# Hybrid attention encoder on eight cores: the second layer's output projection as three fp32r products, and five waits reordered or made finer

## The chip, the cores and the metric

One Trainium2 chip; the kernel runs on 8 cores at once. Every core computes the last 128 rows of its own window of 1024 rows and reads all weights, so the cores don't exchange anything. The metric is the device time of the slowest core, in microseconds.

## The reference

Two layers (DEPTH 2), D_MODEL 1024, 1024 rows. Mixer A has 8 heads with a relative-position bias and looks back 8 chunks of 64 rows; mixer B has 8 query heads, 2 key/value heads, rotary positions and a sink, and looks back one chunk.

```python
for l in range(DEPTH):
    h = rmsnorm(x, norm_g[l])
    proj = jnp.einsum('bsd,de->bse', h, w_in[l])
    qa, ka, va, za, qb, kb, vb, zb, ga, gb = jnp.split(proj, split_idx, axis=-1)
    ya = attention_A(qa, ka, va, rel_bias[l]);  yb = attention_B(rope(qb), rope(kb), vb, sinks[l])
    ya = jnp.einsum('bse,ed->bsd', ya * jax.nn.silu(za), w_a_out[l])
    yb = jnp.einsum('bse,ed->bsd', yb * jax.nn.silu(zb), w_b_out[l])
    merged = jax.nn.sigmoid(ga) * ya + jax.nn.sigmoid(gb) * yb
    x = x + jnp.einsum('bsd,de->bse', merged, w_out[l])
return rmsnorm(x, final_g)
```

(The names attention_A and attention_B stand for two functions of the reference.)

## The kernel before

**Number parts.** Most products of layer 0 are made from two fp32r parts of each operand: hi is a Copy to fp32r (ScalarE, or GpSimd for some weights), lo is the subtraction raw - hi (VectorE or GpSimd), and `mm3` (lines 1075 to 1078) issues three products, hi*hi, hi*lo and lo*hi, into one PSUM group. Where a product is done on raw F32 operands there is one `pe.matmul`, which the trace shows as two matmul instructions. Before the change the second layer's one-tile products are of that kind: queries, z, gates (line 1126, "whole" blocks), branch products (line 1451) and the output projection (line 1440).

**Order.** Each engine has one program written out by hand, and the engines meet only in semaphores. `steps(l)` walks the attention units of a layer. In step s TensorE does the scores of unit s (`qk`), some pieces of the input projection (`FILL`), the transposes of unit s-2 (`tr`, line 1211) and the value products of unit s-3 (`av`, line 1224). ScalarE does the exponentials, the evacuations (`evac_hi`), the hi parts of the turned probabilities (`p_hi`, line 1583). VectorE does the maxima (line 1937), reciprocals, `evac_lo`, the low parts `p_lo` (line 1965) and the output additions `y_add` (line 1974). GpSimd makes the bias sums (line 953), the scaling of probabilities (line 982) and low parts of weights (line 920). SyncE issues all loads, in one order, each behind its own wait.

**Query pieces of layer 0** (kind "Q"): ScalarE does four Copies (lines 1510 and 1511, for u = 0 and 1) and then raises `pj_hi`; VectorE waits for `pj_hi` and does four subtractions (lines 1869 and 1870).

**Weight blocks kB and vB of layer 0** (numbers 12 and 13): both hi parts are made in step 25, both low parts in step 26 on VectorE (line 1847); mixer B's key and value pieces start in step 28.

**Gate stage of layer 0** (after the attention): for each pair i = 1 to 7 TensorE does products X11, S2, the branch B product, X12, S3, S1, X22, S4. `first_product(i)` (ScalarE, line 1682) copies the X11 product to p1, which X12's product waits for; u2, u3, c22, c21, c12 are VectorE sums (lines 2115, 2120, 2125, 2129, 2135) that cut the quarters of a gate out of the products; X22's product waits for u3. s2 and s4 (lines 2102, 2109) build operand sums of the next pair; `gated_a`, `both`, `merged_lo` (lines 2142, 2159, 2167) merge gates and branches.

**The tail**, layer 1 after its attention, for the one remaining tile of 128 rows. TensorE waits for all gate rows (`g2_out`), then does eight branch products in BRANCH_ORDER, (chunk c, branch br) = (0,0), (1,0), (0,1), (1,1), (2,0), (2,1), (3,0), (3,1), 4 matmuls of 128x256 each. VectorE multiplies each with its gate (line 2258) and adds the two branches (line 2263), which counts three `mm_done` per c. TensorE turns merged chunk c with two transposes (line 1428), ScalarE copies it with scale 0.5 to `mg[1]` (line 1771), and the output projection makes four rows f of 256 columns from eight chunks k each (line 1440). VectorE adds row f to the residual (line 2271), multiplies with the final gain (line 2277); ScalarE sums squares of the first three (line 1470), GpSimd adds them up (lines 1067, 1069), VectorE takes the last square sum (line 2275), GpSimd the inverse root (line 1071), and the two halves are scaled and stored.

The weights of the output projection are blocks OUT1 to OUT1+7, two for each row. Blocks 0 to 3 go to `wx_raw` and are loaded from step 12 on, blocks 4 to 7 go to `w_raw` slots 6, 7, 4, 5 and are loaded after `steps(1)`, each when the gate block that held its slot has been used.

## Time and profile before

| | |
|---|---|
| timed runs | 725.36 and 726.25 us, median 725.81 |
| profiled execution | 726.62 us |
| its span (slowest core, 5) | 724.6 us; the cores 721.7 to 724.6 |
| granted TensorE clock, mean of a core | 0.997 to 0.999 |
| busy: TensorE, VectorE, ScalarE, GpSimd | 710.7, 461.0, 330.3, 337.6 us |

"Busy" of TensorE includes the time in which a matmul drains, so it says that matmuls lie close together, not that they run at their peak. Lines in the rows are those of the kernel before. A row of the timeline or of the chain starts with its start in us from the span's start, then its length in us; xN merges N instructions. "[0.72 <-DVE pt L1965]" is idle time of the engine ahead of the instruction and what ended it. "issue" in the chain is time in which the engine waited for nothing that the profile shows. 128x1024 is partitions by elements.

### The profile page before, as it was taken

What the parts mean: (1) busy time and instruction counts of PE and PEld (TensorE: products, weight loads), DVE (VectorE), ACT (ScalarE), POOL (GpSimd) and SP (SyncE); (2) the same over time, 40 slices, a digit from 0 to 9 for tenths busy, and PEclk for the clock granted to TensorE, in tenths of its full rate; (3) what the DMA queues carried; (4) which work ended last, traced back from release to release, by engine and by line L of the source; (5) the groups of instructions that cost most, each with busy time, mean ns of one, the idle gap of its engine ahead of it and who ended that gap; (6) DMA issues with size and microseconds to landing.
All of it is one profiled execution on the core that took longest, in us unless ns stands there. A gap on an engine that the chain in (4) does not pass through costs nothing.

```text
span 724.6 us, 12566 instructions; the slowest of 8 cores (721.7 to 724.6 us)
## 1 busy us (share of the span) xinstructions
PE 710.7 (98%) x4686; PEld 676.1 (93%) x4686; DVE 461.0 (64%) x1013; ACT 330.3 (46%) x772; POOL 337.6 (47%) x328
## 2 busy tenths in 40 slices
PE   8999999999999999999999999999999999999996
PEld 6999999999999999999999999998888899989885
DVE  4864776676878887766998878784154335663322
ACT  4634775665655554546354444453212225443201
POOL 2525776654687357844544443341686026331000
PEclk9999999999999999999999999999999999999999
DMA  8433315312112231121203222336314044596770
GB/s 258 134 124 111 105 49 142 100 30 77 48 24 81 70 117 60 59 59 60 88 32 114 73 74 74 110 138 205 138 64 153 1 149 167 189 313 232 251 242 30
DMA packets 27230, 82.32 MB, mean 114 GB/s; under 512 B 4097, under 2 KB 4993, under 8 KB 27170
## 3 DMA queue, kind: packets, MB, share of 16 engines
q1 hardware_dynamic: 27170, 81.52, 34.6%
q8 instruction: 38, 0.62, 0.4%
q14 instruction: 22, 0.18, 0.1%
HBM read 79.76 MB, written 5.82 MB: 118 GB/s over the span
## 4 chain that ended last, share of the span: by engine, by line
PE 84%; DVE 7%; issue 4%; ACT 3%; DMA 1%; POOL 1%; POOLq 0%; SPq 0%; DVEq 0%; ACTq 0%
PE acc L1076 20%; PE acc L1078 20%; PE acc L1077 20%; PE acc L1126 6%; PE acc L1224 2%; PE acc L1211 2%; PE acc L1451 2%; PE acc L1089 2%; DVE pt L1965 1%; PE acc L1440 1%; PE acc L1186 1%; PE acc L1187 1%; PE acc L1199 1%; DVE s L1937 1%; PE acc L1152 1%
## 5 line engine op out<-in xcount | busy, mean ns | idle before, releaser
L1076 PE MATMUL acc<-hTb,w_hi 128*128 128x320 f32 x352 | 109.5, 311 | 0.0
L1078 PE MATMUL acc<-hTb,w_lo 128*128 128x320 f32 x352 | 108.8, 309 | 0.0
L1077 PE MATMUL acc<-hTb,w_hi 128*128 128x320 f32 x352 | 108.8, 309 | 0.0
L920 POOL TENSOR_TENSOR w_lo<-w_raw,w_hi 128x1024 fp32r<-128x1024 f32 x36 | 91.1, 2530 | 15.5 <-ACT w_hi L1477 13.3
L982 POOL TENSOR_SCALAR s<-s,small 128x640 f32<-128x640 f32 (+1 forms) x48 | 37.5, 782 | 84.7 <-DVE small L1953 84.6
L953 POOL TENSOR_TENSOR bm<-bias,pad_f 128x640 f32<-128x640 f32 (+1 forms) x48 | 74.2, 1546 | 0.9
L1566 ACT ACTIVATE s<-s,small 128x640 f32<-128x640 f32 (+1 forms) x48 | 39.0, 812 | 61.1 <-DVE small L1937 60.9
L1077 PEld LDWEIGHTS acc<-hTb,w_hi 128*128 128x128 f32 x352 | 66.2, 188 | 0.2
L1076 PE MATMUL acc<-w_hi,hTb 128*128 128x256 f32 (+1 forms) x216 | 66.4, 307 | 0.0
L1076 PEld LDWEIGHTS acc<-hTb,w_hi 128*128 128x128 f32 x352 | 66.2, 188 | 0.2
L1078 PEld LDWEIGHTS acc<-hTb,w_lo 128*128 128x128 f32 x352 | 66.1, 188 | 0.0
L1078 PE MATMUL acc<-w_hi,hTb 128*128 128x256 f32 (+1 forms) x216 | 65.4, 303 | 0.0
L1077 PE MATMUL acc<-w_lo,hTb 128*128 128x256 f32 (+1 forms) x216 | 65.3, 302 | 0.0
L1965 DVE TENSOR_TENSOR pt<-acc,pt 128x384 fp32r<-128x384 f32 (+2 forms) x88 | 41.0, 504 | 35.7 <-ACT pt L1583 35.6
L1026 POOL TENSOR_TENSOR ring_lo<-ring_raw,ring_hi 128x512 fp32r<-128x512 f32 x16 | 25.8, 1618 | 76.6 <-ACT ring_hi L1603 76.6
L1583 ACT ACTIVATE pt<-acc 128x384 fp32r<-128x384 f32 (+2 forms) x88 | 35.4, 449 | 35.2 <-PE acc L1211 34.9
L914 POOL TENSOR_SCALAR w_hi<-w_raw 128x1024 fp32r<-128x1024 f32 x26 | 27.3, 1050 | 43.9 <-DMA w_raw<-weights 43.9
L1078 PEld LDWEIGHTS acc<-w_hi,hTb 128*128 128x128 f32 x216 | 41.2, 191 | 1.6
L1077 PEld LDWEIGHTS acc<-w_lo,hTb 128*128 128x128 f32 x216 | 41.2, 191 | 1.6
L1076 PEld LDWEIGHTS acc<-w_hi,hTb 128*128 128x128 f32 x216 | 41.2, 191 | 1.5
L1937 DVE CUSTOM_DVE_ANT_0 s<-acc,bm 128x640 f32<-128x640 f32 (+1 forms) x48 | 38.1, 794 | 4.2 <-PE acc L1187 3.1
L1126 PE MATMUL acc<-w_raw,h 128*128 128x256 f32 x176 | 39.9, 380 | 0.0
(291 smaller groups left out, 2035.0 us busy)
## 6 DMA issues: line engine op xcount, KB each, us to landing
w_raw<-weights SPq DMA_DIRECT2D x72, 512.0 KB, 5.4
pair_raw<-weights SPq DMA_DIRECT2D x14, 512.0 KB, 5.4
wy_raw<-weights SPq DMA_DIRECT2D x12, 512.0 KB, 7.8
bias<-bias_dram SPq DMA_DIRECT2D x16, 320.0 KB, 4.5
xt<-x SPq DMA_DIRECT2D x8, 512.0 KB, 11.6
ring_raw<-weights SPq DMA_DIRECT2D x16, 256.0 KB, 3.1
wo_raw<-weights SPq DMA_DIRECT2D x6, 512.0 KB, 7.9
bias_dram<-ext_dram SPq DMA_DIRECT2D x1, 2560.0 KB
```

The lines of the kernel that those rows point to most:

```text
L914: pool.tensor_scalar(hi, raw, 1.0, 1.0, ALU.mult, ALU.mult).then_inc(hi_pool, 1)
L920: pool.tensor_tensor(lo, raw, hi.bitcast(F32), ALU.subtract).then_inc(lo_pool, 1)
L953: pool.tensor_tensor(bm_of(t)[:, 0:w], bias[head(t) % BIAS_BUFS][:, SW - w:SW], pad_f[:, k0:k0 + w], ALU.add).then_inc(bm_done, 1)
L982: pool.tensor_scalar(s, s, rinv[:, i, 0:1], 1.0, ALU.mult, ALU.mult).then_inc(pr_done, 1)
L1076: pe.matmul(dst, stat[0], mov[0], start=first, stop=False, skip_group_check=read_between)
L1077: pe.matmul(dst, stat[0], mov[1], start=False, stop=False, skip_group_check=read_between)
L1078: return pe.matmul(dst, stat[1], mov[0], start=False, stop=last, skip_group_check=read_between)
L1126: mm = pe.matmul(bank(n)[:, 0:256], h7[:, k, :], whole_pair(x.blocks[0], k), start=k == 0, stop=k == KC - 1)
L1566: act.activation(s, s, ACT.Exp, bias=nmax[:, i, 0:1], scale=-1.0, accum_out=esum[:, i, 0:1]).then_inc(ex_done, 1)
L1583: act.activation(dst, src, copy).then_inc(ph_done, 1)
L1937: dve.tensor_tensor_reduce(s_of(t)[:, 0:w], scores_psum(t), bm_of(t)[:, 0:w], -SCALE, 3e38, ALU.add, ALU.min, nmax[:, i, 0:1]).then_inc(mx ...
L1965: dve.tensor_tensor(lo, src, hi.bitcast(F32), ALU.subtract).then_inc(pl_done, 1)
```

## The change

1. **Output projection of layer 1 in parts.** Each of the 32 matmuls on raw F32 becomes an `mm3`. ScalarE makes the hi part of each weight block (`out_hi`, 128x1024): blocks 0 to 3 after `steps(1)`, 4 and 5 after the first row Copy, 6 after the third, 7 after the fourth. VectorE makes the low parts (`out_lo`) between its merges: blocks 0 and 1 after merge (0,0), 2 after (1,0), 3 after chunk 1, 4 and 5 after the last row part, 6 and 7 after the residual of row 0. The merged rows get a low part too (`row_lo`, 128x256, VectorE), and TensorE waits for `mg_l` where it waited for `mg_h`. New buffers: `wx_hi` over the keys of layer 1; low parts lie over the raw ones. The order on TensorE becomes: row 0 chunks 0 to 3, last transposes, row 0 chunks 4 and 5, row 1 chunks 0 to 5, then chunks 6 and 7 of rows 0 and 1, then rows 2 and 3.
2. **TensorE's wait for `g2_out`** moves from before the first branch product to before (1,1), the fourth.
3. **Query pieces of layer 0:** a semaphore `q_hi` after the first two Copies lets VectorE start the first two subtractions; before the other two it waits for `pj_hi`.
4. **vB's low part** (block 13) is made one step later.
5. **Gate stage, i = 7:** ScalarE's `first_product(7)` moves ahead of Tanh c12(6), the hi part of S4(7) and the first merged Copy.
6. **Gate stage, i = 6:** VectorE's s4(7) moves behind u3(6).

The diff, without the declarations of semaphores:

```diff
 STAGE_NO, ROPE_NO = rank(STAGED), rank(("KV", "QB"))
-KV_NO, G2_NO, Z2_NO = rank(("KV",)), rank(("G2",)), rank(("Z2",))
+KV_NO, G2_NO, Z2_NO, Q_NO = rank(("KV",)), rank(("G2",)), rank(("Z2",)), rank(("Q",))
...
     for n in some:
-        LOW_AT[0].setdefault(s + (n in IN_A), []).append(n)
+        LOW_AT[0].setdefault(s + (n in IN_A) + (n == W[0, "vB", 0]), []).append(n)
 LATE1 = W[1, "ab", 0]
...
         wx_raw = at("wx_raw", [P, 4, KC, P], F32, 156)
+        wx = [at("wx_hi", [P, 4, KC, P], F32R, 40), at("wx_lo", [P, 4, KC, P], F32R, 156)]
         xt = at("xt", [P, ST, D], F32, 156)
...
         mg = [[at("mg0_hi", [P, KC, NB], F32R, 40), at("mg0_lo", [P, KC, NB], F32R, 88)],
-              at("mg1", [P, KC, P], F32, 144)]
+              [at("mg1_hi", [P, KC, P], F32R, 144), at("mg1_lo", [P, KC, P], F32R, 148)]]
         gate = [at(f"gate{i}", [P, NB], F32, 188 + 2.5 * i) for i in range(2)]
...
             return (wx_raw, wo_raw, wy_raw)[s // 4 - SLOTS // 4][:, s % 4:s % 4 + 2, k, :]
+
+        def out_parts(n):
+
+            s = slot(n)
+            if s < SLOTS:
+                return w_raw[:, s], w_hi[:, s], w_lo[:, s]
+            return [w[:, s - SLOTS] for w in (wx_raw, *wx)]
+
+        def out_pair(n, k):
+
+            s = slot(n)
+            if s < SLOTS:
+                return [w[:, s:s + 2, k, :] for w in (w_hi, w_lo)]
+            return [w[:, s - SLOTS:s - SLOTS + 2, k, :] for w in wx]
...
             pe.wait_ge(y_done, END[1])
-            pe.wait_ge(g2_out, len(G2))
...
                 if c >= 2:
-                    pe.wait_ge(mg_h, 2 * KC + c - 1)
+                    pe.wait_ge(mg_l, 2 * KC + c - 1)
                 for i in range(2):
...
                 if chunks[0] == 0:
-                    pe.wait_ge(*landed(n))
-                    pe.wait_ge(*landed(n + 1))
+                    pe.wait_ge(wo_l, 2 * f + 2)
                     if f >= 2:
...
                 for k in chunks:
-                    pe.wait_ge(mg_h, 2 * KC + k // 2 + 1)
-                    mm = pe.matmul(o_psum(1, f)[:, 0:256], mg[1][:, k, :], whole_pair(n, k), start=k == 0, stop=k == KC - 1)
+                    pe.wait_ge(mg_l, 2 * KC + k // 2 + 1)
+                    mm = mm3(o_psum(1, f)[:, 0:256], [v[:, k, :] for v in mg[1]], out_pair(n, k), k == 0, k == KC - 1, True)
                 return mm
...
                     pe.wait_ge(mm_done, 3 * (c - 2) + br + 1)
+                if (c, br) == (1, 1):
+                    pe.wait_ge(g2_out, len(G2))
                 for k in range(4):
...
             merge_transposes(3)
-            out_row(0, range(4, KC)).then_inc(o_done, 1)
-            for f in range(1, 4):
+            out_row(0, range(4, 6))
+            out_row(1, range(6))
+            for f in range(2):
+                out_row(f, range(6, KC)).then_inc(o_done, 1)
+            for f in range(2, 4):
                 out_row(f, range(KC)).then_inc(o_done, 1)
...
                         ins = act.activation(q[rows_of(1 - u), 1, cols], ps[rows_of(u), 0:320], copy)
+                        if u == 0:
+                            ins.then_inc(q_hi, 1)
                 elif x.kind == "KV":
...
             for i in PAIRS:
+                if i == 7:
+                    first_product(i)
                 if i > 1:
...
                 merged_hi(i - 1, 0)
-                first_product(i)
+                if i < 7:
+                    first_product(i)
                 if i < 6:
...
+            def out_hi(i):
+                raw, hi, _ = out_parts(OUT1 + i)
+                act.wait_ge(*landed(OUT1 + i))
+                act.activation(hi, raw, copy).then_inc(wo_h, 1)
+
+            for i in range(4):
+                out_hi(i)
             for c in range(4):
                 act.wait_ge(mt_ps, c + 1)
-                act.activation(mg[1][:, 2 * c:2 * c + 2, :], merge_psum(c).rearrange("p (k s) -> p k s", k=2), copy,
+                act.activation(mg[1][0][:, 2 * c:2 * c + 2, :], merge_psum(c).rearrange("p (k s) -> p k s", k=2), copy,
                                scale=0.5).then_inc(mg_h, 1)
+                if c == 0:
+                    out_hi(4)
+                    out_hi(5)
+                elif c == 2:
+                    out_hi(6)
+            out_hi(7)
             for c in range(3):
...
                 x, ps = PIECES[n], bank(n)
-                dve.wait_ge(pj_hi, OUT_NO[n])
+                if x.kind == "Q":
+                    dve.wait_ge(q_hi, Q_NO[n])
+                else:
+                    dve.wait_ge(pj_hi, OUT_NO[n])
                 if x.kind == "V":
...
                     for u in range(2):
+                        if u == 1:
+                            dve.wait_ge(pj_hi, OUT_NO[n])
                         q, src = q_st[0][x.a % 2][u], ps[rows_of(u), 0:320]
...
                     operand_low(i + 1, "X12")
-                    s4(i + 1)
+                    if i < 6:
+                        s4(i + 1)
                     u3(i)
+                    if i == 6:
+                        s4(i + 1)
                 if i < 7:
...
+            def out_lo(i):
+                raw, hi, lo = out_parts(OUT1 + i)
+                dve.wait_ge(wo_h, i + 1)
+                dve.tensor_tensor(lo, raw, hi.bitcast(F32), ALU.subtract).then_inc(wo_l, 1)
+
+            def row_lo(c):
+                hi, lo = [v[:, 2 * c:2 * c + 2, :] for v in mg[1]]
+                dve.wait_ge(mg_h, 2 * KC + c + 1)
+                dve.scalar_tensor_tensor(out=lo, in0=merge_psum(c).rearrange("p (k s) -> p k s", k=2), scalar=0.5,
+                                         in1=hi.bitcast(F32), op0=ALU.mult, op1=ALU.subtract).then_inc(mg_l, 1)
+
             dve.wait_ge(g2_out, len(G2))
...
                                              op0=ALU.add, op1=ALU.mult).then_inc(mm_done, 1)
+                    if (c, br) == (0, 0):
+                        out_lo(0)
+                        out_lo(1)
+                    elif (c, br) == (1, 0):
+                        out_lo(2)
+                    elif (c, br) == (2, 1):
+                        row_lo(0)
                 dve.wait_ge(mm_done, 3 * c + 2)
...
                                   ALU.add).then_inc(mm_done, 1)
+                if c == 1:
+                    out_lo(3)
+            row_lo(1)
+            row_lo(2)
+            row_lo(3)
+            out_lo(4)
+            out_lo(5)
             t = QT[1][0]
...
                 dve.tensor_tensor(y_fin[:, cols], xv, g_row[:, cols], ALU.mult).then_inc(fin_x, 1)
+                if c == 0:
+                    out_lo(6)
+                    out_lo(7)
             dve.wait_ge(fin_x, 4)
```

## Rows read from the trace of the kernel before

**Rows 1.** The page's busy table: busy us (share), instructions.

```profile
PE 710.7 (98%) x4686; PEld 676.1 (93%) x4686; DVE 461.0 (64%) x1013; ACT 330.3 (46%) x772; POOL 337.6 (47%) x328
```

**Rows 2.** TensorE's waits, whole span: us in total, times, longest.

```profile
PE acc L1211 <- DVE pt L1965: 1.1, 2, 0.7
...
PE acc L1076 <- ACT p L1682: 0.6, 1, 0.6
...
PE acc L1186 <- DVE q L1870: 0.3, 1, 0.3
PE acc L1076 <- DVE gate L2120: 0.2, 1, 0.2
```

**Rows 3.** Chain that ended last, 684 to 726 us: start, length, what.

```profile
689.21 0.74 issue
689.95 10.60 PE acc L1451 x48
...
704.66 1.73 PE acc L1440 x8
...
706.60 8.65 PE acc L1440 x40
```

**Rows 4.** Chain, 200 to 240 us: first and last of 27 three-product instructions.

```profile
201.82 0.12 PE acc L1076
...
204.95 0.12 PE acc L1078
```

**Rows 5.** Timeline of the tail, ScalarE and VectorE.

```profile
692.02 0.42 DVE L2258 SCALAR_TENSOR_TENSOR h_f<-h_f,acc 128x256 f32<-128x256 f32 x1 [4.16 <-PE acc L1451]
...
700.80 0.38 ACT L1771 ACTIVATE mg<-acc 128x256 f32<-128x256 f32 x1 [11.17 <-PE acc L1428]
...
704.26 0.42 DVE L2258 SCALAR_TENSOR_TENSOR h_f<-h_f,acc 128x256 f32<-128x256 f32 x1 [1.30 <-PE acc L1451]
```

**Rows 6.** The tile wx_raw: its loads and their time to landing.

```profile
L763 SPq DMA_DIRECT2D wx_raw<-weights x4: 433/502/1155, 678.6 to 680.9; - x4
...
DMA to landing us min/median/max: 8.5/9.3/12.4
```

**Rows 7.** DMA issues by line, 686.0 to 686.1 us: median us to landing.

```profile
w_raw<-weights SPq DMA_DIRECT2D x1, 512.0 KB, 15.4
```

**Rows 8.** Chain, 180 to 270 us: VectorE's two weight subtractions.

```profile
182.02 2.27 DVE w_lo L1847 x2
```

**Rows 9.** Timeline, 176 to 190 us: ScalarE and TensorE.

```profile
180.32 1.05 ACT L1477 ACTIVATE w_hi<-w_raw 128x1024 fp32r<-128x1024 f32 x1
...
183.43 0.77 ACT L1583 ACTIVATE pt<-acc 128x384 fp32r<-128x384 f32 x2
...
184.96 0.63 PE L1211 MATMUL acc<-ident,s 128*128 128x128 f32 x4 [0.72 <-DVE pt L1965]
```

**Rows 10.** Chain, 56 to 96 us: last Copy and last subtraction of a query piece.

```profile
63.10 0.44 ACT q L1511
...
65.06 0.50 DVE q L1870
```

**Rows 11.** Timelines of GpSimd, VectorE and TensorE, 480 to 489 us.

```profile
485.05 2.66 POOL L920 TENSOR_TENSOR w_lo<-w_raw,w_hi 128x1024 fp32r<-128x1024 f32 x1
...
480.73 0.49 DVE L2159 TENSOR_TENSOR gate<-gate,gate 128x320 f32<-128x320 f32 x1
...
485.48 2.58 DVE L2159 TENSOR_TENSOR gate<-gate,gate 128x320 f32<-128x320 f32 x1
488.17 0.49 DVE L2120 TENSOR_TENSOR gate<-acc,p 128x320 f32<-128x320 f32 x1
...
480.88 0.31 PE L1076 MATMUL acc<-t_hi,last_hi 128*128 128x320 f32 x1
...
482.50 0.31 PE L1078 MATMUL acc<-t_hi,last_lo 128*128 128x320 f32 x1
...
488.77 0.36 PE L1076 MATMUL acc<-t_hi,last_hi 128*128 128x320 f32 x1
```

More of the change, by code:

```diff
@@ L492, in build @@
          masks_set, sinks_set, bias_set, bm_done, hi_act, hi_pool, lo_pool, lo_dve, sq_done, ms_done, rt_done, root_sum,
-         xs_done, ht_ps, ht_hi, ht_lo, pj_done, pj_hi, pj_out, rope_m, rope_o, rt_ps, vb_hi, z2_tanh, z2_out, g2_out,
+         xs_done, ht_ps, ht_hi, ht_lo, pj_done, pj_hi, q_hi, pj_out, rope_m, rope_o, rt_ps, vb_hi, z2_tanh, z2_out, g2_out,
          qk_done, sk_done, mx_done, ex_done, ri_done, pr_done, tr_done, ph_done, pl_done, av_done, y_half, y_mid, y_done,
          zy_done, yg_h, yg_l, g_done, op_hi, op_lo_pool, op_lo_dve, sum_pool, sum_dve, op_done, evac_done, p1_done, cut_done,
-         tanh_done, merge_done, t_sum, t_hi, t_lo, yo_done, mm_done, mt_ps, mg_h, mg_l, o_done, x_new, fin_x, fin_act, fin_y) = [
+         tanh_done, merge_done, t_sum, t_hi, t_lo, yo_done, mm_done, mt_ps, mg_h, mg_l, wo_h, wo_l, o_done, x_new, fin_x, fin_act, fin_y) = [
              sem(n) for n in (
@@ L499, in build @@
                  "masks_set sinks_set bias_set bm_done hi_act hi_pool lo_pool lo_dve sq_done ms_done rt_done root_sum "
-                 "xs_done ht_ps ht_hi ht_lo pj_done pj_hi pj_out rope_m rope_o rt_ps vb_hi z2_tanh z2_out g2_out "
+                 "xs_done ht_ps ht_hi ht_lo pj_done pj_hi q_hi pj_out rope_m rope_o rt_ps vb_hi z2_tanh z2_out g2_out "
                  "qk_done sk_done mx_done ex_done ri_done pr_done tr_done ph_done pl_done av_done y_half y_mid y_done "
                  "zy_done yg_h yg_l g_done op_hi op_lo_pool op_lo_dve sum_pool sum_dve op_done evac_done p1_done cut_done "
-                 "tanh_done merge_done t_sum t_hi t_lo yo_done mm_done mt_ps mg_h mg_l o_done x_new fin_x fin_act fin_y").split()]
+                 "tanh_done merge_done t_sum t_hi t_lo yo_done mm_done mt_ps mg_h mg_l wo_h wo_l o_done x_new fin_x fin_act fin_y").split()]
         def hi_engine(n):
```

## The prediction

> **What bounds the kernel now.** I read the page's busy table first: TensorE is busy for 710.7 of 724.6 us [rows 1], so the matmul stream is the kernel. VectorE, with 461 us, can only matter through a wait. The second view was TensorE's own waits. They are few and short, and four groups bear on the wait edits: 0.3 us for the query parts, 1.1 us in two pieces for the attention parts, 0.6 and 0.2 us in the gate stage [rows 2]. The fifth is in rows 3. The third was the chain that ended last, over the tail: 0.74 us of issue, then branch products, then L1440, the layer-2 output projection, which starts at 704.66 and whose last-but-one piece ends at 706.60 + 8.65 = 715.25 [rows 3]. Eight matmul instructions of L1440 take 1.73 us there, 0.216 each, and each matmul of the program is two of them (4 chunks give x8), so 0.432 us. Four rows of 8 chunks make 32 such matmuls, 13.8 us. The profiled execution was 726.62 us with a span of 724.6; the median of the two timed runs is 725.81. I make the sum against the span and take it from the median, 0.8 us below the profiled time.
>
> **The projection itself.** It becomes 32 x 3 fp32r products of 128x256. In layer 0, 27 consecutive instructions of three-product groups of mixer B's key and value pieces, which have 256 columns, start between 201.82 and 204.95, so (204.95 - 201.82)/26 = 0.120 us each [rows 4]. New cost 32 x 0.36 = 11.52 us, old 13.84: **2.3 us less**. The bounds of 0.120 would be 0.107 (a quarter of 0.432, where a product is not slowed by its weight load; 10.3 us) and 0.147 (320-column products, (482.50 - 480.88)/11 [rows 11]; 14.1 us). The row has the same shape, so I keep 0.120.
>
> **The tail with its new work.** First PE's wait for the last gate Tanh moves behind three branch products. The 0.74 us of issue at 689.21 [rows 3] goes, as the operands of branch A were gated long before; VectorE keeps its own wait, which is over before the first product is. So everything that TensorE sets comes 0.74 earlier. The moved wait costs nothing: by (1,1), 5 us on, the Tanh is over.
>
> Prices: a Copy of 128x1024 to fp32r on ScalarE 1.05, a 128x1024 subtraction on VectorE 1.14 (2.27 for two, with GpSimd idle) [rows 8, 9]; a 128x256 Copy 0.38; a 128x256 operation on VectorE 0.42, 0.45 with its start [rows 5]. Eight Copies are 8.4 us and eight subtractions 9.1 us, plus four row parts of 0.42. In the old tail VectorE's first merge is at 692.02; it then waits on the products.
>
> VectorE, played through: merge (0,0) at 691.28; blocks 0 and 1 until 694.0; merge (0,1) is not ready before 694.66, so these are hidden. The sum until 695.5, merge (1,0) until 695.95, block 2 until 697.1, merge (1,1) until 697.55, the sum until 698.0, block 3 until 699.15, merge (2,0) until 699.6. TensorE's (3,1) wants merge (1,1) only at about 701.3. Merge (2,1) until 700.3. Row part 0 waits for ScalarE, which turns 700.80 of the old trace [rows 5] into 700.06 and ends at 700.44; so 700.9. The sum until 701.35; merges (3,0) until 702.2 and (3,1) from 703.52 (704.26 less 0.74) until 703.94, sum until 704.40, row part 1 until 704.86, row part 2 until 705.3.
>
> TensorE: its first output products start at 704.66 - 0.74 = 703.92; chunks 0 and 1 last until 704.64; chunks 2 and 3 need row part 1, at 704.90. **A new stall of 0.26 us.** Before, only ScalarE's Copy lay there. Then chunks 2 and 3 until 705.62, the last two transposes until 705.84, chunks 4 and 5 until 706.56, row 1's first six chunks until 708.72, and the last two chunks of rows 0 and 1 until 709.44 and 710.16. Row part 3 is there at 706.8, hidden by row 1's six chunks; without that reordering it would cost 0.2 us. Blocks 4 and 5 are subtracted until 709.1, a second ahead of row 2 at 710.16. Row 2 ends at 713.04. VectorE does row 0's residual and gain at 709.46 to 710.4, then blocks 6 and 7 until 712.7, 0.3 us ahead of row 3. Row 3 ends at 715.92. In the old trace it ended at 715.25 + 3.46 = 718.71. Behind it nothing changes: residual 1 is late (712.7) and 2 with it (714.0), but ScalarE's square and GpSimd's two sums after it took 1.4 us and are over by 715.6. The tail gives 0.74 + 2.30 - 0.26 = **2.8 us**.
>
> The Copies wait for loads, in order on ScalarE. Blocks 0 to 3 were issued by 680.9 and land 12.4 us after that at the latest [rows 6]: 693.3, before block 3's Copy matters (698). Block 5, issued just before 686.0, took 15.4 us [rows 7]: 701.4. Its Copy is over at 702.6, and the Copy of row part 1 queued behind it comes at 703.74. Slack 1.1 us. The loads' issue waits on earlier products and isn't touched.
>
> **The query parts** (q_hi). VectorE's four subtractions of a query piece started after ScalarE's four Copies, the last at 63.10, and ended at 65.55 [rows 10]. Half of them can start after two Copies, 0.9 us earlier. TensorE waited 0.3 for them [rows 2], so **0.3 us** is all. The other query pieces show no wait of TensorE. The extra wait on VectorE for the second half is met by then.
>
> **vB's low part a step later.** VectorE does kB's and vB's subtractions together, 182.0 to 184.3, and the attention part behind them releases TensorE at 184.96, after 0.72 [rows 8, 9]. Without the second one, VectorE is free at 183.2, but ScalarE's Copies of the attention parts begin only at 183.43 and the first of two (0.77 together [rows 9]) ends some 0.45 later; so the part ends at 184.35 in place of 184.8, and the output additions behind it, which the products wait on, move by 0.36. I take **0.36 us**; bounds 0 and 0.9. The moved subtraction falls at 186, where VectorE idles 1 us; its first use is a step later. It costs nothing, or 0.5 us of hidden time beside GpSimd's bias sum.
>
> **The gate stage, two edits.** S4(7)'s sum goes behind u3(6): TensorE's wait of 0.2 [rows 2] goes. The Copy of the first product, p1(7), moves ahead of three other Copies and Tanhs: TensorE waited 0.6 for it [rows 2]; X11(7) gives way to S2(7) at 480.88 [rows 11] and is done by 481.1, so the Copy can run then, between a weight Copy and the Tanh. TensorE would then be 0.8 us ahead, less 0.2 at S3(7), which needs u2. But X22(7) needs u3(7), and VectorE's u3(7) runs from 488.17 to 488.66, while X22(7) started at 488.77 [rows 11]: already at the limit. What holds u3(7) is the sum before it, 2.58 us long beside GpSimd's weight subtraction (485.05 to 487.7), where the same sum took 0.49 at 480.73 [rows 11]. None of that is moved: the waits in front of it are those for the merged Copy and for Tanh c12, both unchanged. So I cost both edits at **0**: the 0.8 us becomes a wait at X22(7). The bounds are 0 and 0.8. The Trainium skill, "SBUF — State Buffer", section "Who interferes with whom", says that a VectorE instruction with two SBUF inputs contends with a GpSimd instruction that reads SBUF, and that the later one is blocked until the other ends. The 2.58 beside 0.49 agrees. By that rule the eight subtractions of the tail would be at risk too, if GpSimd had work there.
>
> Sum: 2.8 + 0.3 + 0.36 + 0 = 3.4 us. 725.8 - 3.4 = **722.4 us**. Savings in the middle reach the end, since the later chain starts again and again from matmuls.
>
> **Rivals.**
> A, the gate stage keeps its gain: VectorE's slow sum might fall differently against GpSimd's work once TensorE is ahead. For: 2.58 against 0.49 hangs on who starts first. Against: all its triggers are unmoved. 722.4 - 0.8 = 721.6.
> B, the new tail stalls more: VectorE has 0.3 us of room ahead of row 3 and ScalarE 1.1 ahead of row part 1. A landing 2 us later, or 1 us more in VectorE's queue, costs about 1 us: 723.4. The loads of blocks 0 to 3 differ by 3.9 us among themselves [rows 6].
> C, the middle waits give nothing, as the next wait takes them: 722.4 + 0.66 = 723.1. Against: no other wait of TensorE stands within 40 us behind either, save the attention wait at 92.7, which is itself set off by matmuls.
> D, the other side: the tail's subtractions have two SBUF inputs, and if one took 2.5 us, like the slow sum [rows 11], and not 1.14, VectorE would need 2.5 us more ahead of row part 1, 1.5 ahead of row 2 and 3 ahead of row 3, and row 3 would end at about 723.0, 4.3 later than now: 725.8 + 4.3 - 0.7 = 729.4, slower. (Blocks 0 to 3 then end at 694.2, 696.7, 700.5 and 703.9 and push the merges along; row parts 1 and 3 come at 707.4 and 709.2, blocks 5 and 7 at 714.2 and 720.1.) It decides from about 1.8 us a subtraction. Against it, GpSimd has nothing to do there until the final sums.
> E, the change does less than it says: at 0.147 a product the projection costs 14.1 us, and 2.6 of the 3.4 us are gone: 725.0.
>
> **How the numbers follow.** The forecast 0.52; A 0.15; B 0.17; C 0.09; D 0.03; E 0.04. The range 721.0 to 724.2 holds the forecast, A, B and C, with 0.5 us for the spread of the timed runs (0.9 between the two) and leaves out D, E and a tenth for the unforeseen. A measurement of this kernel tells about 2%, 14.5 us, from no change. No case gives that: within 2% 0.98, slower 0.01, faster 0.01.
>
> **What would show it.** L1440 at 0.120 us an instruction, x96 of them; the 0.7 wait of L1451 gone; a wait of some 0.3 us for the row parts at the second pair of chunks; the waits L1186 for q and L1211 for pt gone or down by 0.5 each; and in the gate stage the wait for p gone but a new one of 0.6 to 0.8 for gate (u3) at X22(7). It is wrong if the tail's subtractions last over 1.3 us, if the last residual comes later than 6.2 us before the end of the span, or if TensorE waits for block 6 and 7's low parts by more than 0.5 us.

## The result, and the profile after

Each comparison sets a changed kernel beside runs of the kernel before on the same chip. The ratio of the kernel after to it is 0.9953, 95% interval 0.9942 to 0.9965; on the median of 725.81 us shown ahead that is 722.4 us, a gain of 3.4. It is within 2%, so "same". The profiled execution took 723.12 us with a span of 721.3, against 726.62 and 724.6.

The busy row of the page, which answers to [rows 1]:

```profile
PE 708.4 (98%) x4718; PEld 675.6 (94%) x4718; DVE 469.4 (65%) x1025; ACT 338.1 (47%) x780; POOL 337.1 (47%) x328
```

VectorE and ScalarE have each some 8 us more work, GpSimd has none, and TensorE is busy for 2.3 us less, as much as the projection was to save. The rest of the gain must be waits. TensorE's waits after, which answer to [rows 2] (total in us, times, longest):

```profile
PE acc L1091 <- DVE gate L2161: 0.5, 1, 0.5
PE acc L1226 <- DVE pt L2006: 0.4, 1, 0.4
...
PE acc L1091 <- DVE w_lo L1883: 0.3, 1, 0.3
PE acc L1091 <- DVE p L2156: 0.3, 1, 0.3
PE acc L1091 <- DVE mg_lo L2305: 0.2, 1, 0.2
```

The waits of [rows 2] for the query parts (0.3) and for the Copy p (0.6) are gone, and the one for the attention parts fell from 1.1 to 0.4. The one for the gate sum u3 has moved from pair 6 to pair 7 and grown from 0.2 to 0.5. Three waits are new: 0.3 for u2 (`p`), 0.3 for a weight's low part, and 0.2 for a row part of the new projection.

The chain that ended last, in the tail, which answers to [rows 3] (start, length, what):

```profile
688.86 10.36 PE acc L1466 x48
...
702.93 0.43 DVE h_f L2313
...
703.82 0.35 DVE mg_lo L2305
...
704.21 0.38 PE acc L1091
704.59 0.12 PE acc L1092
...
709.98 2.27 DVE w_lo L2300 x2
```

The 0.74 us of issue is gone; the branch products take 10.36 us, not 10.60; a stall on the second row part is new; then the products come every 0.12 us, in threes. (The 0.38 at 704.21 is not a distance between starts: the timeline has the next product at 704.43, 0.22 later.) VectorE's timeline of the same stretch:

```profile
706.20 2.35 DVE L2300 TENSOR_TENSOR w_lo<-w_raw,w_hi 128x1024 fp32r<-128x1024 f32 x2
...
709.90 2.35 DVE L2300 TENSOR_TENSOR w_lo<-w_raw,w_hi 128x1024 fp32r<-128x1024 f32 x2
...
715.50 0.42 DVE L2340 TENSOR_TENSOR xr<-acc,xr 128x256 f32<-128x256 f32 x1 [1.66 <-PE acc L1093]
```

Two subtractions take 2.35 us, 1.17 each (a single one is recorded at 1.22, and they overlap a little); blocks 6 and 7 are over at 712.25, just ahead of row 3; and at the last residual VectorE had been idle for 1.66 us: TensorE sets the end.

**What a wait of TensorE costs.** The idle time in brackets counts from the modelled end of the instruction before. In the stream of 128x256 fp32r products each lasts 0.28 us while the starts are 0.12 apart, so a product normally starts 0.16 before the one ahead of it ends. Raw F32 instructions last 0.38 and start 0.216 apart, which again is 0.16. Behind a wait this overlap is lost on top of the bracketed time, and the second product comes some 0.1 late. So waits are priced here by starts: the distance between starts across the wait and the one behind it, each less the distance in the stream.

**Where the gain is.** The table gives stages, each (but for the tail) the time between two starts on one core, as the median of the eight cores. A launch offset drops out of it. "First scores" is the first product of attention in layer 0 (63 to 66 us); "unit 28", "unit 29" are scores on both sides of the moved subtraction (near 184 and 190 us). "To projection 0" ends with the first product of layer 0's output projection. "Tail" runs from the end of the last gate product of layer 1 to the last residual.

| | first scores to unit 28 | to unit 29 | to projection 0 | tail |
|---|---|---|---|---|
| before | 120.76 | 125.34 | 426.62 | 29.52 |
| after | 120.09 | 125.23 | 426.45 | 26.64 |

2.88 us lie in the tail and 0.17 between the first scores and layer 0's projection. Ahead of the first scores, where the query wait was, 0.47 us are gone: from the start of the product before them to their own start it takes 0.64 us before and 0.17 after, on every core within 0.01. The stretch from projection 0 to the tail (196.32 and 196.31) and the one behind the last residual (5.83 and 5.80) have hardly changed. The stages add up to 3.5 us; the whole time says 3.4, with an interval from 2.5 to 4.2.

### The profile page after: what moved, and what is told of

It is laid out like the page before. It is cut to its first block, busy times and chain, and to the rows that moved or that the text cites. A ratio compares the mean times of both kernels' runs of the same rounds, so it can differ in the third digit from the quotient of the medians.

```text
span 721.3 us, 12649 instructions; the slowest of 8 cores (718.0 to 721.3 us)
## 1 busy us (share of the span) xinstructions
PE 708.4 (98%) x4718; PEld 675.6 (94%) x4718; DVE 469.4 (65%) x1025; ACT 338.1 (47%) x780; POOL 337.1 (47%) x328
## 4 chain that ended last, share of the span: by engine, by line
PE 83%; DVE 8%; issue 4%; ACT 3%; DMA 1%; POOL 1%; POOLq 0%; SPq 0%; DVEq 0%; ACTq 0%
PE acc L1091 20%; PE acc L1092 20%; PE acc L1093 20%; PE acc L1141 6%; PE acc L1239 2%; PE acc L1226 2%; PE acc L1466 2%; PE acc L1104 2%; DVE pt L2006 1%; PE acc L1201 1%; PE acc L1202 1%; PE acc L1214 1%; DVE s L1978 1%; DMA xt<-x 1%; PE acc L1167 1%
```

## The experiments

Each edit is made on the kernel after; most undo or change one thing, and the sections that take several together say so. Where a run has one timing only, its verdict rests on the stages, which mostly differ by a few hundredths of a microsecond between kernels whose code for a stage is the same (the tail of four of them: 26.64, 26.64, 26.64, 26.65). One spot is less steady. Between units 24 and 28 single cores lose up to 0.66 us in kernels with the moved low part, as the section on vB shows. The median of the eight cores hides this but once: with the rows in plain order, whose code up to the tail is that of the kernel after, five cores lost time there, and its medians are 125.47 and 426.67, 0.24 and 0.22 above after's.

### The projection in raw F32 again

```diff
-                    pe.wait_ge(mg_l, 2 * KC + k // 2 + 1)
-                    mm = mm3(o_psum(1, f)[:, 0:256], [v[:, k, :] for v in mg[1]], out_pair(n, k), k == 0, k == KC - 1, True)
+                    pe.wait_ge(mg_h, 2 * KC + k // 2 + 1)
+                    mm = pe.matmul(o_psum(1, f)[:, 0:256], mg[1][0].bitcast(F32)[:, k, :], whole_pair(n, k), start=k == 0, stop=k == KC - 1)
...
-            out_row(0, range(4, 6))
-            out_row(1, range(6))
-            for f in range(2):
-                out_row(f, range(6, KC)).then_inc(o_done, 1)
-            for f in range(2, 4):
+            out_row(0, range(4, KC)).then_inc(o_done, 1)
+            for f in range(1, 4):
```

The calls of `out_hi`, `out_lo` and `row_lo` are gone too, and TensorE waits for the loads of the blocks and for `mg_h` again.

> The changed kernel with the output projection back on raw F32 operands (32 matmuls, no parts of weights or rows, rows in order), the other five edits kept. Theory: the projection is worth 32 x (0.432 - 0.36) = 2.3 us less the 0.3 us stall ahead of chunks 2 and 3, so this kernel takes 2.0 us more than the changed one: span about 723.3, and 1.3 us less than the kernel before, which are the 0.35 us of the middle and the 0.98 us of the branch products' wait. Rival: the tail's work for parts costs more than the stall shows, and the projection alone gives less than 1.5 us.

Measured: ratio 0.9979 (0.9968 to 0.9989), 724.3 us; tail 28.55, which is 1.91 more than after. Its chain:

```profile
688.67 10.36 PE acc L1467 x48
...
703.14 1.73 PE acc L1454 x8
...
705.09 8.65 PE acc L1454 x40
```

The projection is again 0.216 us an instruction, while the branch products keep their 10.36: the wait edit is independent of it. 1.91 is the 2.30 of the products less 0.39 for the new stall, which comes to 0.42 by its starts (0.44 and 0.22 us between starts in place of 0.12 and 0.12).

### The wait for the last gate Tanh put back

```diff
             pe.wait_ge(y_done, END[1])
+            pe.wait_ge(g2_out, len(G2))
...
-                if (c, br) == (1, 1):
-                    pe.wait_ge(g2_out, len(G2))
```

> The changed kernel with TensorE's wait for the last gate Tanh back in front of the first branch product. Theory from the trace of the changed kernel: the wait cost 0.74 us of issue and 0.24 more in the first products behind it (48 products 10.60 before, 10.36 after), so the first merge and all behind it come 1.0 us later. Rival, as forecast: 0.74.

Measured: 722.58 us (one timing); tail 27.62, 0.98 more. Its chain:

```profile
687.37 0.74 issue
688.11 10.60 PE acc L1465 x48
```

The 0.74 is idle time behind the modelled end of the last gate product. By starts, 1.12 us pass from that product to the first branch product, where the stream has 0.22, and 0.29 to the one behind it. 0.90 + 0.07 makes up the 0.98, within 0.01. The 10.60 against 10.36 is this lost overlap and the one late start; the other branch instructions keep their 0.216. This edit with the projection, 0.98 + 1.91, gives the 2.88 of the tail.

### The rows of the projection in their plain order

```diff
-            out_row(0, range(4, 6))
-            out_row(1, range(6))
-            for f in range(2):
-                out_row(f, range(6, KC)).then_inc(o_done, 1)
-            for f in range(2, 4):
+            out_row(0, range(4, KC)).then_inc(o_done, 1)
+            for f in range(1, 4):
```

> The changed kernel with the output projection's rows in order (row 0 to its end, then row 1), all parts kept. Theory: row 0's chunks 6 and 7 come at 705.86 on the changed kernel's scale and wait for row part 3, ready at 706.28: a wait of 0.4 us, the last residual 0.4 us later. Rival: row 0's residual and gain come earlier, VectorE ends blocks 6 and 7 earlier, and nothing is lost.

Measured: 722.79 us; tail 27.12, 0.48 more. Its timeline on TensorE:

```profile
702.94 0.28 PE L1093 MATMUL acc<-wx_hi,mg_lo 128*128 128x256 f32 x1
703.38 0.39 PE L1091 MATMUL acc<-wx_hi,mg_hi 128*128 128x256 f32 x1 [0.16 <-DVE mg_lo L2302]
703.60 0.28 PE L1092 MATMUL acc<-wx_lo,mg_hi 128*128 128x256 f32 x1
...
705.01 0.28 PE L1093 MATMUL acc<-wx_hi,mg_lo 128*128 128x256 f32 x1
705.51 0.39 PE L1091 MATMUL acc<-wx_hi,mg_hi 128*128 128x256 f32 x1 [0.22 <-DVE mg_lo L2302]
705.73 0.28 PE L1092 MATMUL acc<-wx_lo,mg_hi 128*128 128x256 f32 x1
```

The wait of 0.16 is that of the kernel after. The 0.22 is new, for row part 3. By starts it is 0.50 us across the wait and 0.22 to the next product, each less 0.12: 0.38 + 0.10 = 0.48, which is what the tail lost.

### Query parts all behind the last Copy

```diff
-                if x.kind == "Q":
-                    dve.wait_ge(q_hi, Q_NO[n])
-                else:
-                    dve.wait_ge(pj_hi, OUT_NO[n])
+                dve.wait_ge(pj_hi, OUT_NO[n])
```

> The changed kernel with the query parts as before: VectorE waits for all four Copies. Theory: TensorE's wait of 0.3 us ahead of the first scores is back, and everything behind stands 0.3 us later. Rival: nothing, as the attention's own chain takes it up.

Measured: 723.21 us; first scores to unit 29 125.33, against 125.23 after. The first scores on TensorE, here:

```profile
65.43 0.34 PE L1093 MATMUL acc<-hTa,w_lo 128*128 128x384 f32 x1
66.08 0.47 PE L1201 MATMUL acc<-k,q 128*128 128x512 f32 x1 [0.32 <-DVE q L1908]
66.39 0.39 PE L1202 MATMUL acc<-k,q 128*128 128x512 f32 x1
```

and in the kernel after:

```profile
65.26 0.33 PE L1093 MATMUL acc<-hTa,w_lo 128*128 128x384 f32 x1
65.44 0.39 PE L1201 MATMUL acc<-k,q 128*128 128x512 f32 x1
65.66 0.40 PE L1202 MATMUL acc<-k,q 128*128 128x512 f32 x1
```

The bracket says 0.32, but from the product before the scores to the scores it takes 0.66 us here and 0.17 after, on all eight cores within 0.01. That is 0.49, and 0.10 more follows behind: the edit is worth 0.6 us.

### vB's low part back beside kB's

```diff
-        LOW_AT[0].setdefault(s + (n in IN_A) + (n == W[0, "vB", 0]), []).append(n)
+        LOW_AT[0].setdefault(s + (n in IN_A), []).append(n)
```

> The changed kernel with vB's low part back in step 26. Theory from the trace of the changed kernel: the scores of unit 28 are back from 0.93 to 0.35 us ahead of the kernel before, the wait of 0.3 for the low part at the key and value piece goes, and from unit 29 on the matmuls stand where they stand in the changed kernel, within 0.05 us. Rival, as forecast: 0.36 us later for good.

Measured: 723.50 us; to unit 28 120.67, 0.58 later than after; to unit 29 125.25, 0.02 later. So the edit's gain is real at unit 28 and lost before unit 29. The kernel after shows where, first on TensorE, then on VectorE:

```profile
186.71 0.35 PE L1091 MATMUL acc<-w_hi,hTa 128*128 128x256 f32 x1 [0.32 <-DVE w_lo L1883]
```
```profile
185.40 1.21 DVE L1883 TENSOR_TENSOR w_lo<-w_raw,w_hi 128x1024 fp32r<-128x1024 f32 x1
```

The subtraction moved to 185.40 and ends at 186.61, and the first product that reads it follows at once. By starts this wait costs 0.55 us (0.60 and 0.20 in place of 0.12 and 0.12), which is nearly all of the 0.58. The wait for pt became a wait for w_lo.

There is a second cost, which the median hides. Once VectorE no longer holds up pt, ScalarE's weight Copy of that step (the one in [rows 9]) does when its load lands late. In the plain-order run's core 1 the Copy waited 0.55 us for `w_raw`, TensorE waited 0.78 for pt, and unit 29 came at 125.89 against 125.25 with vB's part back. Of the 96 cores in the twelve runs in which vB's part is no longer made beside kB's on VectorE, 22 reached unit 28 late, by 0.08 to 0.66 us, each with its Copy set off by the load; in the kernel after's own profile it was none. With both parts together (before, and this run) the Copy was late by up to 0.4 us on seven of 16 cores too, and unit 28 did not move. So this edit alone gains 0.02 us where the load is in time and loses up to 0.6 where it isn't.

### vB's low part at the old time, but on GpSimd

The edit above, and:

```diff
-            return "dve" if n <= 1 or n in (W[0, "kB", 0], W[0, "vB", 0]) or (n >= BEFORE1 and n % 2) else "pool"
+            return "dve" if n <= 1 or n == W[0, "kB", 0] or (n >= BEFORE1 and n % 2) else "pool"
```

> The changed kernel with vB's low part made by GpSimd in step 26 (kB's stays on VectorE). Theory: VectorE had no room for it in either step (a wait of 0.7 before, of 0.3 at the next matmuls after the change); on GpSimd it runs from about 183.9 to 186.4, the wait of 0.3 at the key and value piece falls to below 0.1, and the scores of unit 29 come 0.3 us earlier than in the changed kernel. Rival: GpSimd takes 3.2 us, as some of these did, and TensorE waits for it as long or longer.

Measured: 723.07 us; to unit 28 120.08, to unit 29 124.87, 0.36 less than after, and still 0.39 less at projection 0 (426.06). GpSimd:

```profile
183.87 2.38 POOL L935 TENSOR_TENSOR w_lo<-w_raw,w_hi 128x1024 fp32r<-128x1024 f32 x1
```

TensorE's only wait from 180 to 190 us:

```profile
PE acc L1239 <- issue: 0.2, 1, 0.2
```

GpSimd needs twice VectorE's time and still ends at 186.25, ahead of the first use. With VectorE relieved and the part early enough, a gain of 0.36 against after (0.38 against the run with vB's part back) lasts. That it equals the forecast 0.36 is chance: the forecast came from another placing, and the wait for pt that it priced gave 0.58.

### The two gate edits undone

`first_product(i)` goes back behind `merged_hi(i - 1, 0)` for every pair:

```diff
-                if i == 7:
-                    first_product(i)
...
-                if i < 7:
-                    first_product(i)
+                first_product(i)
...
-                    if i < 6:
-                        s4(i + 1)
+                    s4(i + 1)
                     u3(i)
-                    if i == 6:
-                        s4(i + 1)
```

> The changed kernel with both gate-stage edits undone: the first product's Copy behind the merged Copy again, s4(7) ahead of u3(6) again. Theory: no change, within 0.1 us: TensorE waits 0.6 for p1(7) and 0.2 for u3(6) as before, and the 0.5 us for u3(7) and 0.3 us for u2(7) go. Rival: the edits did give their 0.8 us, and this kernel takes 0.6 to 0.8 us more.

Measured: ratio 0.9954 (0.9937 to 0.9971), not to be told from after's; to projection 0 426.54, 0.09 more. Counted from unit 28 on it is 306.44 against 306.35, where five other runs with the same code for this stretch have 306.35 to 306.37, so the 0.09 is small but outside their spread. The two edits were only undone together, so what each gives is not shown. In the kernel after TensorE waits at two places instead, for u2 and for u3:

```profile
484.13 0.42 PE L1091 MATMUL acc<-hTb,last_s_hi 128*128 128x320 f32 x1 [0.25 <-DVE p L2156]
...
488.43 0.41 PE L1091 MATMUL acc<-t_hi,last_hi 128*128 128x320 f32 x1 [0.49 <-DVE gate L2161]
```

VectorE and GpSimd of the kernel after, at the sum ahead of u3(7):

```profile
485.20 2.58 DVE L2200 TENSOR_TENSOR gate<-gate,gate 128x320 f32<-128x320 f32 x1
487.88 0.49 DVE L2161 TENSOR_TENSOR gate<-acc,p 128x320 f32<-128x320 f32 x1
```
```profile
484.78 2.65 POOL L935 TENSOR_TENSOR w_lo<-w_raw,w_hi 128x1024 fp32r<-128x1024 f32 x1
```

As in [rows 11], the sum takes 2.58 us beside GpSimd's subtraction. The next runs take that neighbour away.

### GpSimd held back until u3(7)

```diff
             half_lo(7, "S4")
+            pool.wait_ge(cut_done, CUT_NO[7, "u3"])
             for n in range(LATE0 + 2, NW):
```

> The changed kernel with one wait more: GpSimd starts the low part of weight block LATE0+2 only when u3(7) is cut. Theory: the sum ahead of u3(7) takes 0.5 us and not 2.58, since nothing of GpSimd runs beside it; u3(7) comes by 487, TensorE's wait of 0.49 at X22(7) goes, and its matmuls come 0.5 us earlier from there, unless the low parts of the last two blocks, each 2.4 us and now from 487 on, come after 491.9, when the projection of layer 0 needs them. Rival: the sum is slow for another reason and the wait stays.

Measured: ratio 0.9957 (0.994 to 0.9974); to projection 0 426.58, no gain. The sum on VectorE, and then TensorE at layer 0's output projection:

```profile
485.64 0.49 DVE L2201 TENSOR_TENSOR gate<-gate,gate 128x320 f32<-128x320 f32 x1
```
```profile
492.60 0.47 PE L1092 MATMUL acc<-w_hi,mg_hi 128*128 128x512 f32 x1 [0.72 <-POOL w_lo L935]
```

The sum is at 0.49, and X22(7) comes 0.65 sooner after the first scores (422.17 against 422.82). But the held subtraction is now needed itself: the wait has only moved once more, and the gain expected here did not come.

### GpSimd held back only until the sum is over

```diff
             half_lo(7, "S4")
+            pool.wait_ge(merge_done, merge_no(6, 1, 2))
             for n in range(LATE0 + 2, NW):
```

> The changed kernel with GpSimd's low part of block LATE0+2 held back to the end of the sum ahead of u3(7) (in e4_pool_waits it waited for u3(7) itself, 0.9 us more, and TensorE then waited 0.7 for the last low part). Theory: the sum takes 0.5 us, the wait at X22(7) goes, and the last two low parts end near 488.2 and 491.6 on the changed kernel's scale, before the projection of layer 0 needs them at 491.7: the first product of that projection comes 0.4 to 0.5 us earlier, against the changed kernel. Rival: it stands where it did, as the low parts or a merged row's part are then the last to come.

Measured: 722.24 us; to projection 0 425.67, 0.78 less than after. On GpSimd:

```profile
485.26 5.04 POOL L935 TENSOR_TENSOR w_lo<-w_raw,w_hi 128x1024 fp32r<-128x1024 f32 x2 [0.96 <-DVE gate L2201]
```

GpSimd loses a microsecond and both its parts are still in time; of TensorE's waits from 478 to 495 us only the one for u2 is left.

### The same hold with the gate edits undone

> The kernel of e9_pool_waits2 (GpSimd's low part of LATE0+2 held back) with both gate-stage edits undone, as in e2_gate_back. Theory: the edits are worth 0.8 us, but only where u3(7) doesn't hold TensorE; so the first product of layer 0's projection comes 0.8 us later here than in e9_pool_waits2, about where it was in the changed kernel. Rival: holding GpSimd back gives its 0.8 us by itself, and this kernel stands where e9_pool_waits2 stands.

Measured: 723.85 us; to projection 0 426.47. TensorE's wait there, from 478 to 495 us:

```profile
PE acc L1092 <- ACT p L1703: 0.6, 1, 0.6
```

| to projection 0 | GpSimd as it was | GpSimd held |
|---|---|---|
| gate edits undone | 426.54 | 426.47 |
| gate edits in | 426.45 | 425.67 |

Alone, the edits give 0.09 and the hold 0.07. Together they give 0.87. Two waits lay one behind the other: without the edits it is the Copy p that holds TensorE, without the hold it is u3. Taking away either one handed its time to the other.

### GpSimd made busy in the tail

```diff
+            pool.wait_ge(qk_done, END[1])
+            pool.wait_ge(yo_done, 1)
+            pool.tensor_tensor(s_buf[1][0][:, :], pad_f[:, 0:NB], pad_f[:, 0:NB], ALU.add).then_inc(fill_done, 1)
+            for i in range(13):
+                pool.wait_ge(fill_done, i + 1)
+                pool.tensor_tensor(s_buf[1][0][:, :], pad_f[:, 0:NB], pad_f[:, 0:NB], ALU.add).then_inc(fill_done, 1)
```

Fourteen additions in SBUF, of which nothing is used.

> The changed kernel with 14 additions of 128x640 on GpSimd, with SBUF operands, one after another from the first branch product on (about 22 us; they compute nothing that is used). Theory: VectorE's subtractions with both inputs in SBUF are held up as the sum in the gate stage is (2.58 in place of 0.49), the low parts come late, and TensorE waits for them: the last residual 2 us later at least. Rival: they run side by side and nothing moves, and the long sums of the gate stage have another cause.

Measured: 728.73 us, where the kernel before had 726.43 on the same chip; tail 32.62, 5.98 more than after. GpSimd, then VectorE:

```profile
689.46 1.25 POOL L1083 TENSOR_TENSOR s<-pad_f 128x640 f32<-128x640 f32 x1 [17.58 <-PE acc L1473]
690.79 23.65 POOL L1086 TENSOR_TENSOR s<-pad_f 128x640 f32<-128x640 f32 x13
```
```profile
695.30 0.41 DVE L2320 SCALAR_TENSOR_TENSOR h_f<-h_f,acc 128x256 f32<-128x256 f32 x1
695.64 1.94 DVE L2307 TENSOR_TENSOR wx_lo<-wx_raw,wx_hi 128x1024 fp32r<-128x1024 f32 x1
...
697.94 1.03 DVE L2332 TENSOR_TENSOR h_f<-h_f,h_f 128x256 f32<-128x256 f32 x1
698.89 2.27 DVE L2307 TENSOR_TENSOR wx_lo<-wx_raw,wx_hi 128x1024 fp32r<-128x1024 f32 x1
```

Seven of the eight subtractions take 1.94 to 2.28 us, where each takes 1.22 by itself in the kernel after; the eighth began as an addition was ending and took 1.22. A sum of two SBUF tiles takes up to 1.03, not 0.42; a merge with one operand in PSUM keeps its 0.41. (The Trainium skill, "SBUF — State Buffer", section "Who interferes with whom", tells the two-SBUF-input case apart in the same way; the rows agree.) TensorE's waits in the tail:

```profile
PE acc L1098 <- DVE w_lo L2307: 2.7, 1, 2.7
PE acc L1449 <- DVE h_f L2332: 0.8, 1, 0.8
PE acc L1098 <- DVE mg_lo L2312: 0.6, 1, 0.6
```

That is 4.1 us; the kernel after has 0.2. On three cores (3, 6 and 7) that is all, with the overlaps lost at each wait, and their tail is 31.17, 4.5 us more than after. On the slowest core, 0, it is 33.52. There row 3, behind the 2.7, is slow too:

```profile
716.17 0.41 PE L1100 MATMUL acc<-w_hi,mg_lo 128*128 128x256 f32 x1
...
720.65 0.41 PE L1100 MATMUL acc<-w_hi,mg_lo 128*128 128x256 f32 x1
```

These two are 21 products apart, so 0.213 us each in place of 0.120, and over 24 products some 2.2 us. The windows of this core show why. Their columns are the stretch, its length, the busy time of TensorE, its weight loads, VectorE, ScalarE and GpSimd, then the granted clock (1.00, then 0.50), DMA share and GB/s:

```profile
710.00:715.00 5.00, 2.92 (x24) 2.72 (x23) 4.97 (x4) 0.51 (x2) 4.29 (x3) 1.00 0.00 2
715.00:718.00 3.00, 2.42 (x11) 2.42 (x12) 2.04 (x5) 1.02 (x4) 0.56 (x2) 0.50 0.00 0
```

The fall doesn't come everywhere. Behind the same wait of 2.64 or 2.65 us the granted clock was 0.50 for the whole of row 3 on core 0 and for some 15 of its products on cores 1, 2, 4 and 5, and 1.00 throughout on cores 3, 6 and 7. The 5.98 of the median holds some 1.4 us of it.

### Three gains together

GpSimd held as in the second hold, vB's part on GpSimd, and row 1 begun inside row 0's stall:

```diff
-            out_row(0, range(4))
+            out_row(0, range(2))
+            out_row(1, range(2))
+            out_row(0, range(2, 4))
             merge_transposes(3)
             out_row(0, range(4, 6))
-            out_row(1, range(6))
+            out_row(1, range(2, 6))
```

> The changed kernel with both edits of e9_pool_waits2 and e10_vb_pool and, in the tail, row 1's chunks 0 and 1 between row 0's chunks 1 and 2. Theory: 6 products of 0.12 cover the wait of 0.3 us for row part 1, so from the last gate product to the last residual it takes 26.35 us in place of 26.64; the three together 0.3 + 0.3 + 0.4 = 1.0 us less than the changed kernel, 721.7 us. Rival: each moves a wait, and less than 0.4 us is left at the end.

Measured: ratio 0.9939 (0.9925 to 0.9952), 721.4 us. Its interval overlaps that of after, so the whole time doesn't settle it. By the stages it is 1.5 us ahead of after, where 1.0 was expected: to unit 29 124.87 (0.36), to projection 0 425.32 (another 0.77), tail 26.28 (0.36). TensorE has no wait left between 686 and 722 us.

## Why the prediction held, and where it didn't

The time came out as forecast, 3.4 us less, but one step failed and five terms were sized too small, and that these cancel is luck. Four of the five have one cause: a wait of TensorE was priced at its bracketed idle time, without the lost overlap of 0.16 us, or a new stall at its delay alone, and neither had the late start behind it.

- **The projection.** 0.120 us a product [rows 4], taken from the same shape in layer 0, is what the tail shows. The 2.3 stands. Rival E, 0.147 a product, is refuted by the spacing.
- **The stall at the second pair of chunks.** It is at the forecast place and for the forecast reason, VectorE's row part 1. Its size was 0.42 by starts, not 0.26: 0.32 across the wait, and 0.10 for the product behind it. Mixing row 1 in gives 0.36 back.
- **The tail's wait for g2.** Forecast 0.74, measured 0.98: the idle time was priced, not the overlap that it breaks (0.16) and the late start behind it (0.07). The too small gain here and the too small stall above partly cancel. The tail came to 2.88 where the sum said 2.8.
- **The row order.** "Without that reordering it would cost 0.2 us": it costs 0.48, with an idle time of 0.22.
- **The query parts.** Forecast 0.3, measured 0.6: 0.49 at the scores and 0.10 behind them. "TensorE waited 0.3 for them", from which "is all" followed, took the idle time for the cost.
- **vB's low part: the step that failed.** It said of the moved subtraction: "its first use is a step later. It costs nothing", and booked 0.36. The wait for pt did shrink and unit 28 came 0.58 earlier by this edit. But the part's first use is directly behind unit 28's scores, where TensorE now waits 0.32 for it at a cost of 0.55, and about 0.02 is left, or less than nothing on a core whose load is late. I had found a gap on VectorE for it and had not looked up when TensorE would come to it once TensorE itself was earlier.
- **The gate stage.** Booked at 0, measured 0.09. The cause was the forecast one: the sum of 2.58 us beside GpSimd's subtraction. The sign asked for was a wait of 0.6 to 0.8 at X22(7); it is 0.49 there. The other, at S3(7) for u2, was in the working at 0.2 and is 0.25. Rival A's price of 0.8 is what the second hold releases (0.78).
- **Rival B**, a tail with more stalls, didn't come about. Blocks 6 and 7 end just ahead of row 3, as worked out.
- **Rival C**, middle waits that give nothing, is true of one of the two it was about: vB, not the query.
- **Rival D** is a real mechanism with a lower price: subtractions of 1.94 to 2.28 us, not 2.5. With GpSimd kept busy it lengthens the tail by 4.5 us on the cores whose clock stayed at 1.00 and by 6.9 on the slowest, some 2.2 of it by the clock, which I hadn't counted. D had reckoned 7.1 beyond the forecast. It stayed away because GpSimd is idle there.
- **The chances** of the forecast and the rivals already add up to 1.00, so the tenth that the range leaves for the unforeseen was not in them.

The balance: too much by 0.34 (vB); too little by 0.3 (query), 0.09 (gate) and 0.08 (tail). The terms as measured add up to 3.6 us and the stages to 3.5, where the sum had 3.46.

## What to carry to other kernels

When a producer is moved later, look up when its consumer will run in the new order, not in the old. When an edit removes a wait and the time doesn't move, look for the second wait behind it before dropping the edit: here two edits worth 0.09 and 0.07 alone were worth 0.87 together. Price a wait of TensorE by the starts on both sides of it, not by the idle time in brackets: here idle times of 0.16, 0.22, 0.32, 0.32 and 0.74 us cost 0.42, 0.48, 0.55, 0.6 and 0.98. And compare single cores as well as their median: an edit that leaves a load no slack can pay on some cores and lose on others, and the slowest core sets the time.

## What the runs showed of the hardware beyond that

- In the stream an fp32r product of 128x256 lasts 0.28 us and the next starts 0.12 after it. Behind a wait it lasts 0.38 to 0.39 and the next starts 0.22 after it, even where the idle time was only 0.16.
- Behind an idle time of 2.65 us the granted clock was 0.50, the 1.2 GHz level, for all 24 products of row 3 on one core, for some 15 of them on four, and not at all on three (1.00, the 2.4 GHz level). The idle times of 0.16 to 0.8 us in these runs left the products at 0.12.
- The contention of VectorE and GpSimd depends on VectorE's operands: with two in SBUF a 128x1024 subtraction took 1.94 to 2.28 us instead of 1.22, with one in PSUM the time was the same to 0.01. GpSimd pays too: 23.65 us for 13 additions, 1.82 each, where the first, which began ahead of any of the subtractions, took 1.25.
